# A 4-layer decoder trunk on one core: norms made by column halves, and the first unit after each run over both output tiles by half

**Profiler page.** One profiled execution on the slowest core, in us unless ns is written; L12 is line 12 of the kernel. 1 busy time (PEld: TensorE's weight loads), 2 busy tenths in 40 slices (PEclk: granted clock), 3 DMA queues, 4 the chain that ended last, 5 costly groups with the idle time before them and its releaser, 6 DMA issues. The chain is left out here.

```text
span 2561.2 us, 42109 instructions
## 1 busy us (share of the span) xinstructions
PE 2366.8 (92%) x18374; PEld 2220.8 (87%) x18374; DVE 973.4 (38%) x1532; ACT 795.7 (31%) x1006; POOL 241.1 (9%) x181
## 2 busy tenths in 40 slices
PE   4999999899879999997989999998888889999996
PEld 3999999898879999996989999997744489999996
DVE  5222232577532322235342322325456653232324
ACT  4221212367342122124342122124435433212123
POOL 2100100110020010001021000012000102001010
PEclk8999999999989999998989999998889998999998
DMA  7333333212313332332323333333399511222221
GB/s 317 137 134 117 125 138 140 79 56 89 132 50 148 148 124 91 148 132 80 109 83 148 145 136 149 149 120 136 118 367 418 217 66 66 83 83 83 93 72 57
DMA packets 63593, 338.37 MB, mean 132 GB/s; under 512 B 8114, under 2 KB 10290, under 8 KB 33970
## 3 DMA queue, kind: packets, MB, share of 16 engines
q1 hardware_dynamic: 60466, 330.97, 34.0%
q10 hardware_dynamic: 2944, 4.72, 0.5%
HBM read 328.44 MB, written 7.23 MB: 131 GB/s over the span
## 5 line engine op out<-in xcount | busy, mean ns | idle before, releaser
L479 PE MATMUL ps<-hh_hi,w_hi 128*128 128x288 f32 x3456 | 993.6, 302 | 75.2 <-POOL hh_lo L1492 70.9
L479 PE MATMUL ps<-hh_lo,w_hi 128*128 128x288 f32 x3456 | 986.0, 300 | 0.0
L479 PEld LDWEIGHTS ps<-hh_hi,w_hi 128*128 128x128 f32 x3456 | 662.4, 192 | 99.2 <-issue 56.0
L482 PE MATMUL ps<-hh_hi,w_lo 128*128 128x288 f32 x3456 | 746.5, 297 | 0.0
L479 PEld LDWEIGHTS ps<-hh_lo,w_hi 128*128 128x128 f32 x3456 | 664.8, 192 | 0.2
L482 PEld LDWEIGHTS ps<-hh_hi,w_lo 128*128 128x128 f32 x3456 | 567.5, 192 | 0.0
L1111 DVE TENSOR_TENSOR w_lo<-raw,w_hi 128x2048 fp32r<-128x2048 f32 x164 | 375.9, 2292 | 316.9 <-ACT w_hi L729 306.7
L479 PE MATMUL ps<-h_hi,w_hi 128*128 128x288 f32 x1648 | 462.2, 295 | 11.4 <-POOL h_lo L1492 11.4
L479 PE MATMUL ps<-h_lo,w_hi 128*128 128x288 f32 x1648 | 462.6, 295 | 0.0
L729 ACT ACTIVATE w_hi<-raw 128x2048 fp32r<-128x2048 f32 x164 | 312.8, 1907 | 333.3 <-PE ps L482 313.9
L482 PE MATMUL ps<-h_hi,w_lo 128*128 128x288 f32 x1648 | 349.6, 293 | 0.0
(11 more groups left out here) (196 smaller groups left out, 1364.8 us busy)
## 6 DMA issues: line engine op xcount, KB each, us to landing
raw<-in_w_gu SPq DMA_DIRECT2D x88, 1024.0 KB, 4.8
ada<-in_ada_w SPq DMA_DIRECT2D x76, 1024.0 KB, 10.8
raw<-in_w_d SPq DMA_DIRECT2D x32, 1024.0 KB, 4.8
kr<-in_k_cache SPq DMA_DIRECT2D x64, 512.0 KB, 6.9
vr<-in_v_cache SPq DMA_DIRECT2D x64, 512.0 KB, 6.9
raw<-in_w_d SPq DMA_DIRECT2D x16, 768.0 KB, 4.3
raw<-in_w_in SPq DMA_DIRECT2D x8, 1024.0 KB, 4.9
raw<-in_w_kv SPq DMA_DIRECT2D x8, 1024.0 KB, 4.7
```

The lines of the kernel that those rows point to most:

```text
L479: pe.matmul(ps[:, 2 * s + n, 0:TH], whi, r[:, k, TH * n:TH * n + TH], start=(k == 0 and r is rhs_hi), stop=False)
L482: mm = pe.matmul(ps[:, 2 * s + n, 0:TH], wlo, rhs_hi[:, k, TH * n:TH * n + TH], start=False, stop=(k == k_tiles - 1))
```

**Starting point.**

| | before |
|---|---|
| time, median of 3 (lowest to highest) | 2562.23 us (2559.72 to 2563.09) |
| the profiled execution: its time, its span | 2563.45 us, 2561.2 us |
| TensorE (PE) busy | 2366.8 us, 92% |
| VectorE (DVE) busy | 973.4 us, 38% |
| ScalarE (ACT) busy | 795.7 us, 31% |
| GpSimd (POOL) busy | 241.1 us, 9% |
| TensorE clock granted, mean | 0.959 of full |
| the conditioning products, ps<-ada,act_c (19 of 20 bursts) | 70.6 us |

**Reference program.**

```python
def modulate(x, g, shift, scale):
    return rms_norm(x, g) * (1 + scale[:, None, :]) + shift[:, None, :]

for l in range(DEPTH):                                   # DEPTH = 2
    if l == N_A_LAYERS:                                  # layer 1
        hkv = modulate(x, kv_norm_g, kvm[:, :D_MODEL], kvm[:, D_MODEL:])
        kv = hkv @ w_kv                                  # then rotary keys, values
    mod = (c_act @ ada_w[l] + ada_b[l]).reshape(B, N_ADA, D_MODEL)
    hh = modulate(x, norm_g[l, 0], mod[:, 0], mod[:, 1])
    x = x + 0.5 * mod[:, 2, None] * swiglu(hh, ffn_w_gu[l, 0], ffn_w_d[l, 0])
    hh = modulate(x, norm_g[l, 1], mod[:, 3], mod[:, 4])
    m = ...                                              # layer 0: RG-LRU, layer 1: differential attention
    x = x + mod[:, 5, None] * m
    hh = modulate(x, norm_g[l, 2], mod[:, 6], mod[:, 7])
    x = x + 0.5 * mod[:, 8, None] * swiglu(hh, ffn_w_gu[l, 1], ffn_w_d[l, 1])
y = rms_norm(x, final_g)
```

**Modification.** The norm goes by halves of the columns, and VectorE and ScalarE alone make it. In the last down unit the second tile is made half by half, and the sums of the first half are closed (last_sums) while its second half still runs; the seven earlier squares go in as one accumulating matmul. The first unit of a stage goes over both tiles for the first half of the columns, then for the second, k by k as the low parts come; a burst, if the unit has one, stands between the halves, and five bursts are moved, so that the first units 34, 46, 80, 88 and 122 have one, and units 0 and 130 have none. The norm after kv is made in the place of the old hh while kv's last unit runs. The table set of Ln and Exp is loaded at the start of the last down unit. The final output is written by one VectorE pass a tile and half, and stored in four transfers. GpSimd makes no norm tile any more.

```diff
-BURST_UNITS = (3, 8, 13, 18, 23, 28, 49, 55, 61, 67, 73, 91, 95, 100, 104, 109, 113, 118)
+BURST_UNITS = (3, 8, 13, 18, 23, 34, 46, 55, 61, 67, 73, 80, 88, 95, 100, 104, 109, 122)
...
-        mt = [*hf, *sg]
+        ring = [hf[i // 2][:, TH * (i % 2):TH * (i % 2) + TH] for i in range(4)]
...
+            def part(j, t, n, k, rhs_hi, rhs_lo, k_tiles):
+
+                cols = slice(TH * n, TH * n + TH)
+                whi, wlo = w_hi[j][:, k, P * t:P * t + P], w_lo[j][:, k, P * t:P * t + P]
+                out = ps[:, 2 * t + n, 0:TH]
+                pe.matmul(out, whi, rhs_hi[:, k, cols], start=(k == 0), stop=False)
+                pe.matmul(out, whi, rhs_lo[:, k, cols], start=False, stop=False)
+                return pe.matmul(out, wlo, rhs_hi[:, k, cols], start=False, stop=(k == k_tiles - 1))
+
+            def first_unit(u, j, norm, sums, between=None):
+
+                pe.wait_ge(sems["w_lo"], u + 1 + CREDITS["w_lo"])
+                pe.wait_ge(sems["s0_free"], u + CREDITS["s0_free"])
+                pe.wait_ge(sems["s1_free"], u + CREDITS["s1_free"])
+                for n in range(2):
+                    if n == 1:
+                        pe.wait_ge(sems["norm_s"], norm + 1)
+                    for k in range(KT):
+                        pe.wait_ge(sems["norm_lo"], 16 * norm + 8 * n + k + 1)
+                        end = n == 1 and k == KT - 1
+                        for t in range(2):
+                            mm = part(j, t, n, k, hh_hi, hh_lo, KT)
+                            if end:
+                                mm.then_inc(sems["w_done" if t else "out0_full"], 1)
+                        if (n, k) == (0, 1) and sums:
+                            last_sums(sums, 1)
+                        if (n, k) == (0, 3) and between:
+                            between()
+                    if n == 0 and u in BURSTS:
+                        ada_burst(BURSTS[u])
+                if u in BURSTS:
+                    ada_turn(BURSTS[u])
+
+            def unit_with_sums(u, j, kt, st):
+
+                pe.wait_ge(sems["w_lo"], u + 1 + CREDITS["w_lo"])
+                pe.wait_ge(sems["s0_free"], u + CREDITS["s0_free"])
+                tile_products(j, 0, h_hi, h_lo, 0, kt, None, 0, "out0_full")
+                pe.wait_ge(sems["s1_free"], u + CREDITS["s1_free"])
+                for n in range(2):
+                    for k in range(kt):
+                        mm = part(j, 1, n, k, h_hi, h_lo, kt)
+                        if n == 1 and k == 1:
+                            acc_sums(st)
+                        if n == 1 and k == kt - 3:
+                            last_sums(st, 0)
+                    mm.then_inc(sems["w_done" if n else "half_full"], 1)
...
-            def column_sums(st):
-
-                pe.wait_ge(sems["sq_sum"], 9 * st + 9)
+            def acc_sums(st):
+
+                pe.wait_ge(sems["sq_sum"], 8 * st + 8)
                 for n in range(2):
-                    mm = pe.matmul(ps[:, 6 + n, 0:TH], ones, rstd[:, TH * n:TH * n + TH], start=True, stop=True)
-                mm.then_inc(sems["sums_full"], 1)
+                    pe.matmul(ps[:, 6 + n, 0:TH], ones, rstd[:, TH * n:TH * n + TH], start=True, stop=False)
+
+            def last_sums(st, n):
+
+                pe.wait_ge(sems["sq_last"], 2 * st + n + 1)
+                pe.matmul(ps[:, 6 + n, 0:TH], ones, sg[1][:, TH * n:TH * n + TH], start=False, stop=True)\
+                    .then_inc(sems["sums_full"], 1)
...
-                    unit(u0, 0, hh_hi, hh_lo, KT, "norm_lo", n0 - 8)
+                    first_unit(u0, 0, norm, sums)
...
-                                pe.wait_ge(sems["s1_free"], u + 1 + CREDITS["s1_free"])
-                                pe.wait_ge(sems["v_ready"], 2 * i + j + CREDITS["v_ready"])
-                                for b in range(4):
-                                    pe.transpose(ps[:, 4, P * b:P * b + P], vraw[:, P * b:P * b + P], ident)
-                                pe.transpose(ps[0:S_TOK, 5, 0:P], vraw[:, SEQ:T], ident)\
-                                    .then_inc(sems["v_turned"], 1)
+                    after_kv = s["kind"] == "up" and s["rope"] == N_HEADS and s["row"] == 0
+                    for m in range(s["units"]):
+                        u, j = u0 + m, m % 2
+                        if u in firsts:
+                            first_unit(u, j, norm, 0 if after_kv else sums,
+                                       between=(lambda: turn_v(u0 - 1, KT - 1)) if after_kv else None)
+                        elif s["kind"] == "kv" and m == KT - 1:
+                            pe.wait_ge(sems["w_lo"], u + 1 + CREDITS["w_lo"])
+                            pe.wait_ge(sems["s0_free"], u + CREDITS["s0_free"])
...
+                            pe.wait_ge(sems["s1_free"], u + CREDITS["s1_free"])
+                            turn_v(u - 1, m - 1)
+                            for k in range(KT):
+                                for t in range(2):
+                                    for n in range(2):
+                                        mm = part(j, t, n, k, hh_hi, hh_lo, KT)
+                                    if k == KT - 1 and t == 0:
+                                        mm.then_inc(sems["out0_full"], 1)
+                                mm.then_inc(sems["w_done" if k == KT - 1 else "hh_free"], 1)
+                        else:
...
+                        kt = s["k"]
+                        if s["sums"] and m == s["units"] - 1:
+                            unit_with_sums(u0 + m, m % 2, kt, s["stat"])
+                        else:
+                            unit(u0 + m, m % 2, h_hi, h_lo, kt, "h_lo", h_all - kt, by_half=("loaded" in s and m == 0))
+                    if s["last"]:
+                        last_sums(s["stat"], 1)
...
+            act.preload_act_table_set("natural_log_exp_and_others")
...
+            def square_half(st, n):
+
+                act.wait_ge(sems["sq_sum"], 8 * st + KT - 1)
+                cols = slice(TH * n, TH * n + TH)
+                act.activation(sg[1][:, cols], x[:, KT - 1, cols], ACT.Square).then_inc(sems["sq_last"], 1)
+
+            def statistics(st, n):
+
+                act.wait_ge(sems["sums_full"], 2 * st + n + 1)
+                cols = rstd[:, TH * n:TH * n + TH]
+                act.activation(cols, ps[:, 6 + n, 0:TH], ACT.Ln, scale=1.0 / D_MODEL, bias=eps_x)\
+                   .then_inc(sems["ln_ready"], 1)
+                act.wait_ge(sems["ln_ready"], 2 * st + n + 1)
+                act.activation(cols, cols, ACT.Exp, scale=-0.5).then_inc(sems["rstd_ready"], 1)
+
+            def norm_hi(s, n, k):
+
+                i = 8 * n + k
+                cols = slice(TH * n, SEQ if n else TH)
+                act.wait_ge(sems["norm_t"], 16 * s["norm"] + i + 1)
+                act.activation(hh_hi[:, k, cols], ring[i % 4][:, 0:cols.stop - cols.start], ACT.Identity,
+                               bias=mods[:, s["sh"] + k, 0:1]).then_inc(sems["norm_hi"], 1)
+
+            def norm_first(s, sums, freed):
+
+                act.wait_ge(sems["ada_evac"], s["sh"] // 8 + 1)
+                for k in range(KT):
+                    if freed and k < KT - 1:
+                        act.wait_ge(sems["hh_free"], k + 1)
+                    elif freed:
+                        act.wait_ge(sems["w_done"], s["u"] + CREDITS["w_done"])
+                    norm_hi(s, 0, k)
+                    if k == 3 and sums:
+                        statistics(sums, 1)
+
+            def norm_second(s):
+
+                act.wait_ge(sems["norm_sx"], s["norm"] + 1)
+                act.activation(hh_hi[:, :, SEQ:T], s_mod.rearrange("p (k c) -> p k c", k=KT), ACT.Copy)\
+                   .then_inc(sems["norm_shi"], 1)
+                for k in range(KT):
+                    norm_hi(s, 1, k)
+                    if k == 3 and s["u"] in BURSTS:
+                        ada_rows(BURSTS[s["u"]])
...
+            for at, s in enumerate(plan):
                 u0, h0 = s["u"], s["h"]
-                n0 = 8 * s["norm"]
                 if s["kind"] == "norm":
-                    act.wait_ge(sems["mod_ready"], s["norm"] + 1 + CREDITS["mod_ready"])
-                    for i in range(0, 2):
-                        for j in range(4):
-                            k = 4 * i + j
-                            act.wait_ge(sems["norm_t"], n0 + k + 1)
-                            act.wait_ge(sems["norm_lo"], n0 + k - 3 + CREDITS["norm_lo"])
-                            act.activation(mt[j][:, 0:SEQ], nt[j % 2][:, 0:SEQ], ACT.Identity, scale=mod_a[:, k, 0:1],
-                                           bias=mods[:, s["sh"] + k, 0:1]).then_inc(sems["norm_p"], 1)
-                            act.wait_ge(sems["norm_p"], n0 + k + 1 + CREDITS["norm_p"])
-                            act.wait_ge(sems["norm_s"], n0 + k + 1 + CREDITS["norm_s"])
-                            act.activation(hh_hi[:, k, :], mt[j][:, :], ACT.Copy).then_inc(sems["norm_hi"], 1)
```

(168 more changed lines are left out.)

220 lines of the change are left out of this document (75 added, 145 removed).

**Forecast.** TensorE was taken to bound the kernel nearly everywhere, starved around norms. Savings of 60 (four burst norms), 12 (fifth), about 10 (after kv), 4 (start) and about 8 (end) make 94 us: 2562 less 94 is 2468 us, range 2438 to 2500.

**After the run.** Change in run time: -3.0%.

| | before | after |
|---|---|---|
| time, median (lowest to highest) | 2562.66 us (2559.72 to 2564.90), 4 runs | 2483.43 us (2482.33 to 2485.17), 4 runs |
| ratio of the times, 95% interval | | 0.9696 (0.9685 to 0.9708) |
| the profiled execution: its time, its span | 2563.45 us, 2561.2 us | 2485.17 us, 2483.3 us |
| TensorE clock granted, mean | 0.959 | 0.981 |

The kernel is 3.0% faster, 79 us.

A forecast was written before the change was run, and what follows sets the result against it.

The forecast's parts named there:

- TensorE starves around a norm and loses about 21 us there: Each norm before the change: TensorE waits for low parts and column sums, 19 us, and a low clock costs another 2.
- The first product about 2.5 us behind the last one: At a norm after the change: first-half sums closed under the last unit, no table load between, so about 2.5 us.
- VectorE sets the pace at 0.9 to 1.0 us a tile in the first half: First half of a norm: two VectorE passes a tile and half, against six matmuls in 0.8 us; loses 1 to 2 us.
- Three us between the halves, and a burst fills them: Between a norm's halves: VectorE does the sample columns, about 3 us, filled by a burst of some 3.7 us if present.
- A norm with a burst costs 6 us and saves 15, four of them 60: Four norms with a burst in the first unit: each costs about 6 us after the change, saving 15 each, 60 together.
- A norm without a burst costs 9 us after the change and saves 12: The fifth norm of the 21 us kind, without a burst: costs about 9 us after the change, saving 12.
- Late low weights cost 2 to 3 us behind a first unit: Behind the first unit: the next low weights' 2292 ns pass now follows 32 VectorE passes, so 2 to 3 us.
- The norm behind kv saves 10 us: Norm after kv, which needs no new sums and costs about 13 us before: the change saves about 10.
- The start saves 4 us: Start of the kernel: the change saves 4 us.
- The last norm and the output save 8 us: Final norm and output, now in halves and four stores: the change saves about 8 us.
- The way to a slower kernel: VectorE limits whole stages and bursty TensorE keeps half clock: 20 us more on each of seven norms, 2610 us; slower 0.03.

**Why the prediction came out near, and where its terms were off.**

The forecast was 2468 us with a range of 2438 to 2500; the kernel took 2483.4. The main cause of the 79 us is that time in which TensorE stood around each norm is now either shorter or filled with work that had to be done anyway. The largest part that one run isolates is the filling: with only the five moved bursts put back where they were the kernel took 2507.3 us, so their place inside the first units is worth 24 us. One table set for Ln and Exp is worth 14 (without it 2497.4 us). With these and two more parts undone together (one output tile at a time, and the sums behind the last unit) 35 us were left (2526.5 us against 2561.3 before): by the lead over the kernel before, followed unit by unit, some 24 of them lie at the norms made by halves, 5 in the kv units and 6 at the output, and the start takes 1 back. These sizes inside the 35 are read from one trace and were not isolated further; that the low parts moved from GpSimd to VectorE was not tried by itself.

That the forecast lies only 15 us off is partly luck, since its terms were off both ways. Of the lead of 78 us at the end of the profiled executions, 46.2 come from the four norms that got a burst (28.8 at the norms, and 17.4 for four bursts at 4.35 each, gone from other units), where 60 were forecast; 8.5 from the fifth norm (12 forecast); 2.9 from the one behind kv (10). These three are 24.4 too much. Against them stand 8.4 too little: 4.7 in the kv units (nothing forecast), 6.6 at the start (4) and 9.1 at the end (8).

**That TensorE starves around a norm and loses about 21 us there: right.** At the last inner norm 34.9 us passed for 12.6 us of products, so 22.3 were lost, with the granted clock at 0.66. After the change it is 24.0 us. (A norm is named below by the first unit behind it; the last inner norm is that of unit 130.)

**The first product about 2.5 us behind the last one, since the sums are closed under the last unit and no table load stands between: right in size, but the overlap brought no time.** It measured 2.8 us, against 11.1. With the sums put behind that unit again the first product comes 4.8 us behind the last one, so the overlap moves it by 2.0 us, and the other 6.3 are left to the shorter chain (half a square, half the columns, and the low part on VectorE), which was not taken apart further. A table load is no part of it at this norm, where the kernel before has none in the chain either; at units 34, 46, 80 and 122 it has one there, and TensorE's wait for the first low part was 7.2 us against 5.9 here. Yet the kernel with the sums behind the unit took 2481.2 us, the same. What the overlap gives is taken back: the last unit is 1.5 us longer with the sum matmuls in it; ahead of units 34, 80 and 122 TensorE also waits 1.33 us there for the squares; and with the sums behind the unit the clock stayed at 1.00 through the first half, 7.9 us instead of 9.0.

**VectorE sets the pace at 0.9 to 1.0 us a tile in the first half, which loses 1 to 2 us: right for the passes, but a wait was left out.** Its pairs of passes came every 0.86 us in the first half, 0.72 in the second. TensorE's six products at full clock take 0.79. Between its fourth and its fifth low part, however, VectorE stood for 2.05 us: ScalarE makes the second half's 1/sqrt there, in its place in the order, and waits for TensorE's sum of the second half. Rows of the kernel after:

```profile
2047.95 0.50 ACT L845 ACTIVATE rstd<-ps,small 128x288 f32<-128x288 f32 x1 [1.76 <-PE ps L576]
2049.38 0.52 DVE L1269 SCALAR_TENSOR_TENSOR hh_lo<-hf,mods,hh_hi 128x288 fp32r<-128x288 f32 x1 [2.05 <-ACT hh_hi L855]
```

TensorE had fallen behind at half clock and was busy through this stretch; its first half took 9.0 us, which is 2.4 us above the 6.6 of a second half at full clock. With the gaps filled, where the clock stays up, VectorE's wait is 1.07 us and TensorE stands 0.46 us for it.

**Three us between the halves, and a burst fills them: right, but undersized.** TensorE's gap was 2.8 us without a burst. These are VectorE's passes over the sample columns in the kernel after:

```profile
2052.22 0.69 DVE L1294 TENSOR_TENSOR sg<-x,rstd 128x512 f32<-128x512 f32 x1
2052.95 0.69 DVE L1297 TENSOR_TENSOR sg<-sg,mod_a 128x512 f32<-128x512 f32 x1
2053.67 0.69 DVE L1300 TENSOR_TENSOR sg<-sg,mods 128x512 f32<-128x512 f32 x1
2054.28 0.81 DVE L1261 SCALAR_TENSOR_TENSOR hf<-x,mod_a,rstd 128x224 f32<-128x224 f32 x2
2055.13 0.69 DVE L1306 TENSOR_TENSOR hh_lo<-sg,hh_hi 128x512 fp32r<-128x512 f32 x1
```

The prediction gave a burst 3 us. It is worth 4.8: the unit that it left is 4.3 to 4.4 us shorter, and at unit 80 the second half took 6.6 us behind a burst, at a granted clock of 1.00, and 8.1 behind an empty gap, at 0.79.

**A norm with a burst costs 6 us and saves 15, four of them 60: mis-sized, the largest miss.** They saved 46.2, or 11.6 each. At unit 80 the stretch from the last product to the end of the first unit took 22.3 us for 12.6 of products and 3.7 of the burst, so 6.0 us, the whole forecast cost, were lost inside it. Another 2.9 us were lost behind it, for the rotary passes, and 3.1 us ahead of it, in the last down unit: 1.33 of waiting for the squares and the rest for the sum matmuls. So the norm cost 12 us, where 22 were lost before; the burst's own place elsewhere, 4.3 us, is saved on top. The forecast had 2 to 3 us behind the unit in its 6, and nothing ahead of it.

**A norm without a burst costs 9 us after the change and saves 12: wrong, the term was mis-sized.** At unit 130 11.4 us are lost and 8.5 were saved. The forecast left out two things. The clock: TensorE stood 2.8 us twice, and the granted clock behind both gaps was 0.5 for a while, 9.4 us in all (9.0 us at 0.81, and 6.0 us at 0.50). An estimate from these two clocks, 0.19 of the 9.0 us and 0.50 of the 6.0, is 4.7 us lost. With the gaps filled by matmuls that compute nothing the clock stayed at 1.00 and the unit ended 20.3 us behind the last product instead of 24.0, so 3.7 us is what the filled gaps gave back at this unit; the whole kernel took 2476.6 us. A gap alone does not settle it: with the sums behind the last unit TensorE stood 3.0 us and the clock stayed at 1.00 through the 7.9 us behind. Second, the sum matmuls inside the last unit lengthen it by 1.5 us there.

**Late low weights cost 2 to 3 us behind a first unit: oversized, and right in size at two units for another reason.** The wait for low weights was 1.9 us behind unit 0, 0.9 behind 34 and 0.8 behind 46; behind 130 TensorE waited 0.4 us, for ScalarE to empty the first tile's slot. Behind 80 and 122 it was 2.9 us, and what was late was the rotary passes that empty that slot, since both tiles now end together. With one tile at a time these waits vanish and the time is nearly the same, 2485.9 us. So both tiles at once, worth 29 us on the kernel before (2533.2 us), are worth about 2.5 us here, hardly more than the spread of the runs: they fill TensorE's waiting at the norm, and give it back as waiting behind the unit, or at half clock: at unit 130 the 48 products of the second half took 9.4 us and ended 4.5 us behind VectorE's last low part.

**The norm behind kv saves 10 us: wrong.** It saved 2.9, counting the burst taken from unit 91. The first half is indeed made under kv's last unit, but TensorE does not start at once: it stands for 4.2 us ahead of the first product. Both tiles of kv's last unit now end together, and the program has TensorE wait there until the first tile's slot is emptied (s0_free): four copies on ScalarE (2.60 us), then the first rotary pass on VectorE. Rows of the kernel after:

```profile
1260.12 2.60 ACT L1041 ACTIVATE swapped<-ps 32x576 f32<-32x576 f32 x4
1262.86 0.76 DVE L1348 SCALAR_TENSOR_TENSOR rope_a<-ps,cst 128x576 f32<-128x576 f32 x1 [2.21 <-ACT swapped L1041]
1263.72 0.57 PE L493 MATMUL ps<-hh_hi,w_hi 128*128 128x288 f32 x1 [4.19 <-DVE rope_a L1348]
```

And the store of v's last tile now comes late, and ScalarE waits 3.94 us for it to land before it splits the next weights. ScalarE's rows of the kernel after, with its two stores and the split behind them:

```profile
1278.42 0.34 ACTq L1022 DMA_DIRECT2D out_v_prompt<-vt  x1
1278.80 0.48 ACTq L1024 DMA_DIRECT2D out_v_sample<-vts  x1
1282.83 1.91 ACT L808 ACTIVATE w_hi<-raw 128x2048 fp32r<-128x2048 f32 x1 [3.94 <-DMA out_v_sample<-vts]
```

The split begins at 1282.83, VectorE's low part ends at 1287.1, and TensorE stood for another 4.2 us. These two are the longest new waits. That ScalarE's wait could stand behind the split was not tried. Against this stand 4.7 us saved in the kv units, which the prediction did not have: their transposes moved into the next unit, and a unit there takes 13.3 us instead of 14.2.

**The start saves 4 us: undersized.** It saved 6.6 us; without the two lines that place the common table set it saved 2.3, so 4.3 of them are the table set's. Over the whole kernel the set is worth 14 us; the forecast says only that no table load stands between the last product and the first, and has no size for it. Each load took 1.28 us. Where the kernel names the set itself, the trace shows no load at the Ln and Exp lines, and six loads under the last down units (L938) in their place. Without the two lines each Ln and each Exp of six norms had a load of its own, 24 in all.

**The last norm and the output save 8 us: right.** They saved 9.1.

**The way to a slower kernel, VectorE as the limit and the clock low for whole stages: it did not come.** Time at half clock fell from about 210 to 94 us.

**What to carry to other kernels.**

Where the chief engine must stand for a short while, look first for work of its own that can be done at any time and put it exactly there; here five bursts so placed were worth 24 us, about as much as the norms by halves themselves, and at unit 80 the granted clock was 1.00 behind such a burst, where with the bursts put back it was 0.79 behind the empty gap. Parts that serve the same waiting time do not add: both tiles at once brought 29 us alone and next to nothing once the other parts were in. An overlap in the title of a change is worth a test by itself: closing the sums under the last unit brought nothing, since the sums' own matmuls and waits moved into that unit. And where a unit's two tiles end together, what empties the first tile's slot comes late and is paid for behind it.

**What the runs showed of the hardware.**

At the norm of unit 130 in the kernel after, TensorE had two gaps of 2.8 us, and the granted clock was at half behind both: for part of the 9.04 us behind the first (0.81 on the mean), and for the 5.97 us from 2056.33 behind the second (0.50), with 25 matmuls in it, where the 3.40 us from 2062.30 at 0.98 also hold 25. With four matmuls of ones by constants put in each gap (eight records, 2.1 to 2.2 us) it was 1.00 in the gaps and behind them, to the unit's end at 2057.20. The gaps themselves show 1.00 and 0.87: the fall came behind the first gap (1.00 up to 2045.00, 0.69 in the microsecond from there, with the gap's end at 2044.48) and at the end of the second (0.81 in the microsecond from 2055.00, 0.50 from 2056.00). It did not follow every such gap: with the sums behind the last unit the first gap was 3.0 us and the clock stayed at 1.00 for the 7.9 us behind it. What made the difference was not tried.

GpSimd's low part of 128x576 took 1.40 to 1.89 us in the kernel before; VectorE's two half passes took 0.51 to 0.52 us for 288 of these columns and 0.45 us for 224 in the kernel after; the 64 sample columns that are left go in one pass of 0.69 us for all eight tiles.
